# Strassen-like products of a feed-forward layer: two of seven products moved in their order, and PSUM banks shared out as 6 and 2 instead of 5 and 3

## What was changed

The product that is added to both up halves, (a11 - a21) times (b22 - b12), moves from place 5 of the seven to place 3, and those of places 3 and 4 move to 4 and 5; GpSimd forms the weight sums in another order. VectorE reads the moved product's bank after the addition of product 5. The products rotate through six banks (0 to 5) in place of five. The groups of the down projection and the transposes of the first rows have banks 6 and 7 in place of 5, 6 and 7 (the groups of step n = NF + 1 bank 6 alone). The order in which the inputs of a pass are summed and split is changed to suit: input 4 is the last to be split, and the fourth sum of the inputs is written to another block. The number of instructions of each kind stays. Blank lines of the diff are left out.

```diff
--- before.py
+++ after.py
@@ -382,11 +382,11 @@
-SPARE = 5
+SPARE = 6
 A11, A12, A22 = (0, 0), (0, 4), (1, 4)
-SUM_OF = {2: 0, 5: 1, 3: 2, 4: 3}
-SUM_DONE = {2: 2, 3: 1, 4: 3, 5: 4}
+SUM_OF = {2: 0, 3: 1, 4: 2, 5: 3}
+SUM_DONE = {2: 2, 3: 3, 4: 1, 5: 4}
 def pass_of(g):
@@ -419,7 +419,7 @@
-U_ORDER = ((0, 1, 2, 4, 5, 3, 6), (0, 1, 2, 3, 4, 5, 6))
+U_ORDER = (0, 1, 2, 3, 5, 6, 4)
 def weight_items(g, place):
@@ -447,8 +447,8 @@
     uses, bank_of, before = [], {}, {}
     for at, (n, q, j) in enumerate(GROUPS):
         if n == NF + 2 and (q, j) == (0, 0):
-            uses += [("turn", 4 + t, 5 + t % 3) for t in range(4)]
-        uses.append(("group", at, 5 + at % 2 if n == NF + 1 else 5 + at % 3))
+            uses += [("turn", 4 + t, 6 + t % 2) for t in range(4)]
+        uses.append(("group", at, 6 if n == NF + 1 else 6 + at % 2))
         if n == NF + 1:
             uses.append(("turn", q, 7))
     for k, (kind, x, b) in enumerate(uses):
@@ -711,8 +711,8 @@
             return (st_a, st_b)[p][:, 4 * k:4 * k + 4, j * n:j * n + n]
-        U_FROM = ((0, 0), (1, 0), (0, 0), (0, 0), (1, 1), (0, 1), (1, 0))
-        U_SUMS = (0, 0, 2, 4, 0, 1, 3)
+        U_FROM = ((0, 0), (1, 0), (0, 0), (0, 1), (0, 1), (1, 1), (1, 0))
+        U_SUMS = (0, 0, 2, 1, 4, 0, 3)
         def weight_block(g, i):
             if i in SUM_OF:
@@ -1137,9 +1137,9 @@
                 if i == 0:
                     return S["f_x"], g + 1
-                if i == 5:
+                if i == 3:
                     return S["f_p7"], 2 * g + 2
-                return S["f_add"], 5 * g + min(i, 5)
+                return S["f_add"], 5 * g + {1: 1, 2: 2, 4: 3, 5: 4, 6: 5}[i]
             def ffn_product(g, i):
@@ -1147,7 +1147,7 @@
                 n, e = HALF_OF[p], 7 * g + i
                 pe.wait_ge(S["fw_lo"], e + 1)
                 if g % NF == 0:
-                    pe.wait_ge(S["u_lo"], 7 * p + U_ORDER[p].index(i) + 1)
+                    pe.wait_ge(S["u_lo"], 7 * p + U_ORDER.index(i) + 1)
                 if e >= SPARE:
                     pe.wait_ge(*bank_read(*divmod(e - SPARE, 7)))
                 elif i == 2:
@@ -1660,7 +1660,7 @@
                 for e in {3: (0,), 4: (1, 2), 5: (3, 4)}.get(s, ()):
                     weight_hi_ffn(e)
                 if s >= 6:
-                    for i in U_ORDER[0][2 * (s - 6):2 * (s - 6) + 2]:
+                    for i in U_ORDER[2 * (s - 6):2 * (s - 6) + 2]:
                         input_hi(0, i)
             def weights_hi(g, place):
@@ -1671,10 +1671,10 @@
                 if g >= 1:
                     silu(g - 1, 1)
                 if g == NF:
-                    input_hi(1, 5)
+                    input_hi(1, 6)
                 copy_out(g)
                 if g == NF:
-                    input_hi(1, 6)
+                    input_hi(1, 4)
                 if g == NF - 1:
                     input_hi(1, 0)
                 weights_hi(g, 0)
@@ -1696,7 +1696,7 @@
                     input_hi(1, 3)
                 weights_hi(g, 3)
                 if g == NF - 1:
-                    input_hi(1, 4)
+                    input_hi(1, 5)
                 if g == NF + 3:
                     for t in range(4):
                         out_squares(t)
@@ -2067,7 +2067,7 @@
                     dve.wait_ge(S["c_st"], 2 * (4, TILES)[p])
                 else:
                     dve.wait_ge(S["u_sum"], 4 * p + x)
-                    dve.wait_ge(S["u_lo"], 7 * p + x)
+                    dve.wait_ge(S["u_lo"], 7 * p + (1, 2, 4)[x - 1])
                 if x == 0:
                     dve.tensor_tensor(b12, b22, b12, ALU.subtract).then_inc(S["u_sum"], 1)
                 elif x == 1:
@@ -2075,12 +2075,12 @@
                 elif x == 2:
                     dve.tensor_tensor(b21, b21, b11, ALU.subtract).then_inc(S["u_sum"], 1)
                 else:
-                    dve.tensor_tensor(b11, b22, b11, ALU.subtract).then_inc(S["u_sum"], 1)
+                    dve.tensor_tensor(b12, b22, b11, ALU.subtract).then_inc(S["u_sum"], 1)
             def input_lo(p, i):
                 n = HALF_OF[p]
-                dve.wait_ge(S["u_hi"], 7 * p + U_ORDER[p].index(i) + 1)
+                dve.wait_ge(S["u_hi"], 7 * p + U_ORDER.index(i) + 1)
                 dve.tensor_tensor(fu[i][1][:, :, 0:n], staged(p, *U_FROM[i]), fu[i][0][:, :, 0:n].bitcast(F32), ALU.subtract)\
                    .then_inc(S["u_lo"], 1)
@@ -2089,24 +2089,24 @@
                 n, par = HALF_OF[pass_of(g)], g % 2
                 first, x2, x3 = x1[:, 0:n], x23[par][:, 0, 0:n], x23[par][:, 1, 0:n]
                 gate0, gate1 = sg[par][:, 0, 0:n], sg[par][:, 1, 0:n]
-                dst, src = {1: (gate0, first), 2: (x2, first), 3: (x3, x2), 4: (gate1, x3), 6: (x2, x2)}[i]
+                dst, src = {1: (gate0, first), 2: (x2, first), 4: (x3, x2), 5: (gate1, x3), 6: (x2, x2)}[i]
                 dve.wait_ge(S["f_pe"], 7 * g + i + 1)
                 if i < 3:
                     dve.wait_ge(S["f_x"], g + 1)
-                elif i < 5:
-                    dve.wait_ge(S["f_add"], 5 * g + i - 1)
+                elif i < 6:
+                    dve.wait_ge(S["f_add"], 5 * g + i - 2)
                 else:
                     dve.wait_ge(S["f_p7"], 2 * g + 1)
                 dve.tensor_tensor(dst, src, bank((7 * g + i) % SPARE, n), ALU.add).then_inc(S["f_add"], 1)
-            def add_both(g):
+            def add_fourth(g):
                 n, par = HALF_OF[pass_of(g)], g % 2
-                dve.wait_ge(S["f_pe"], 7 * g + 6)
+                dve.wait_ge(S["f_pe"], 7 * g + 4)
                 for x in range(2):
                     dve.wait_ge(S["f_add"], 5 * g + 3 + x)
                     part = x23[par][:, x, 0:n]
-                    dve.tensor_tensor(part, part, bank((7 * g + 5) % SPARE, n), ALU.add).then_inc(S["f_p7"], 1)
+                    dve.tensor_tensor(part, part, bank((7 * g + 3) % SPARE, n), ALU.add).then_inc(S["f_p7"], 1)
             def gated(g, j):
@@ -2210,7 +2210,7 @@
                 if g == NF + 3:
                     add_half(3, 0)
                 if g == NF:
-                    input_lo(1, 5)
+                    input_lo(1, 6)
                 weights_lo(g, 0)
                 if g >= 1:
                     gated(g - 1, 1)
@@ -2218,7 +2218,7 @@
                     input_lo(1, 0)
                     input_sum(1, 1)
                 if g == NF:
-                    input_lo(1, 6)
+                    input_lo(1, 4)
                 pieces_added(g, 0)
                 add_bank(g, 1)
                 if g in (NF + 2, NF + 3):
@@ -2240,30 +2240,30 @@
                     hidden_lo(g - 1, 0)
                 if g == NF - 1:
                     input_lo(1, 2)
-                    input_sum(1, 3)
                 if g == NF + 2:
                     add_half(1, 0)
                 if g == NF + 3:
                     add_half(2, 1)
                 down_lo(g)
-                add_bank(g, 3)
+                add_bank(g, 4)
                 pieces_added(g, 2)
                 if g == NF + 3:
                     add_half(3, 1)
                 if g == NF - 1:
                     input_lo(1, 3)
+                    input_sum(1, 3)
                 weights_lo(g, 3)
                 if g == NF + 3:
                     add_piece(g - 1, 0)
-                add_bank(g, 4)
-                add_both(g)
+                add_bank(g, 5)
+                add_fourth(g)
                 if g == NF + 2:
                     add_half(2, 0)
                 if g == NF + 3:
                     for q in range(1, 4):
                         add_piece(g - 1, q)
                 if g == NF - 1:
-                    input_lo(1, 4)
+                    input_lo(1, 5)
                 if g == NF + 4:
                     out_roots(0, 4)
                 if NF + 4 <= g < NF + 8:
@@ -2437,7 +2437,7 @@
                 a11, a12, a21 = (fraw[g % 2][:, mat, k:k + 4, :] for mat, k in (A11, A12, (1, 0)))
                 a22 = fraw[g % 2][:, 1, 4:8, :]
-                s1, s2, s3, s4 = (sums[g % 2][:, SUM_OF[i], :, :] for i in (3, 2, 5, 4))
+                s1, s2, s3, s4 = (sums[g % 2][:, SUM_OF[i], :, :] for i in (4, 2, 3, 5))
                 pool.wait_ge(S[f"fw_in{g % 2}"], 32 * (g // 2 + 1))
                 if g == 1:
                     pool.wait_ge(S["c_op"], 2 * TILES)
@@ -2446,9 +2446,9 @@
                 pool.tensor_tensor(s1, a21, a22, ALU.add).then_inc(S["fw_sum"], 1)
                 pool.wait_ge(S["fw_sum"], 4 * g + 1)
                 pool.tensor_tensor(s2, s1, a11, ALU.subtract).then_inc(S["fw_sum"], 1)
+                pool.tensor_tensor(s3, a11, a21, ALU.subtract).then_inc(S["fw_sum"], 1)
                 pool.wait_ge(S["fw_sum"], 4 * g + 2)
                 pool.tensor_tensor(s4, a12, s2, ALU.subtract).then_inc(S["fw_sum"], 1)
-                pool.tensor_tensor(s3, a11, a21, ALU.subtract).then_inc(S["fw_sum"], 1)
             def input_sum(p, x):
@@ -2457,7 +2457,7 @@
```

(4 more changed lines are left out.)

## What the kernel has to compute

```python
def rmsnorm(x, g):
    xf = x.astype(jnp.float32)
    y = xf * lax.rsqrt(jnp.mean(xf * xf, axis=-1, keepdims=True) + RMS_EPS)
    return (y * g.astype(jnp.float32)).astype(x.dtype)

def residual_tail(h, oa, ob, g_out_a, g_out_b, w_out, g_ffn, w_gate, w_up, w_down):
    mixed = jnp.concatenate([rmsnorm(oa, g_out_a), rmsnorm(ob, g_out_b)], axis=-1)
    h = h + mixed @ w_out
    u = rmsnorm(h, g_ffn)                       # 1056 x 1024
    return h + (jax.nn.silu(u @ w_gate) * (u @ w_up)) @ w_down   # D_FF = 2816
```

## Baseline

| what | value |
|---|---|
| median of 3 runs | 1370.13 us (1368.15 to 1372.33) |
| the profiled execution, and its span | 1372.33 us, 1369.9 us |
| TensorE matmuls (PE) | 1319.7 us, 96% of the span |
| VectorE (DVE) | 943.0 us, 69%; 8 or 9 tenths in the slices of the FFN |
| ScalarE (ACT), GpSimd (POOL) | 659.9 us (48%), 524.3 us (38%) |
| chain of waits, by engine | PE 78%, DVE 10%, DMA 4%, issue 4% |

### One profiled run, no edit

The page is one execution under the profiler, slowest core; times in us unless marked ns, Lnnn a source line. Parts: engine busy times, 40 slices in busy tenths (PEclk is TensorE's granted clock), DMA queues, the critical chain, the costliest instruction groups (busy, mean ns, idle before and its releaser), DMA issues.

```text
span 1369.9 us, 25904 instructions
## 1 busy us (share of the span) xinstructions
PE 1319.7 (96%) x9497; PEld 1199.9 (88%) x9497; DVE 943.0 (69%) x1899; ACT 659.9 (48%) x1418; POOL 524.3 (38%) x499
## 2 busy tenths in 40 slices
PE   7999999999999899999999999999989999999996
PEld 5989888778887678778899999998989999999996
DVE  6345643332232532368998999999998898899976
ACT  6346564755555553366443444444554433333432
POOL 3045552544434232126544434544342444434300
PEclk9999999999999899999999999999999999999998
DMA  7631115312112353563343333332532444333312
GB/s 208 105 85 36 33 53 164 100 32 82 45 45 79 108 170 125 180 207 101 102 114 108 93 110 106 94 107 78 170 92 78 124 124 154 93 106 96 93 41 76
DMA packets 167235, 141.10 MB, mean 103 GB/s; under 512 B 17280, under 2 KB 143328, under 8 KB 166600
## 3 DMA queue, kind: packets, MB, share of 16 engines
q1 hardware_dynamic: 167112, 139.46, 35.1%
HBM read 116.00 MB, written 23.54 MB: 102 GB/s over the span
## 4 chain that ended last, share of the span: by engine, by line
PE 78%; DVE 10%; DMA 4%; issue 4%; ACT 3%; POOL 1%; SPq 0%; DVEq 0%; ACTq 0%
PE ps L735 23%; PE ps L737 22%; PE ps L736 22%; PE ps L939 3%; DVE fw L2055 2%; DMA x_scratch<-xb 1%; PE ps L869 1%; DMA cb<-c_scratch 1%; PE ps L951 1%; PE ps L816 1%; PE ps L1028 1%; DVE h_lo L2126 1%; DVE y L2149 1%; PE ps L907 1%; DMA ob<-o_scratch 1%
## 5 line engine op out<-in xcount | busy, mean ns | idle before, releaser
L2446 POOL TENSOR_TENSOR sums<-fraw 128x512 f32<-128x512 f32 x44 | 74.3, 1689 | 404.5 <-DMA fraw<-in_w_up 378.3
L735 PE MATMUL ps<-h_hi,dw 128*128 128x272 f32 (+1 forms) x512 | 167.1, 326 | 5.3 <-issue 3.1
L2055 DVE TENSOR_TENSOR fw<-sums,fw 128x512 fp32r<-128x512 f32 x176 | 170.8, 990 | 0.0
L737 PE MATMUL ps<-h_hi,dw 128*128 128x272 f32 (+1 forms) x512 | 166.9, 326 | 0.0
L2402 POOL TENSOR_TENSOR pl_x<-sp_x,ph_x 128x512 fp32r<-128x512 f32 (+5 forms) x120 | 102.2, 865 | 168.5 <-ACT sp_x L1428 167.2
L736 PE MATMUL ps<-h_lo,dw 128*128 128x272 f32 (+1 forms) x512 | 166.0, 324 | 0.0
L1632 ACT ACTIVATE sg<-sg 128x256 f32<-128x256 f32 (+1 forms) x88 | 37.4, 425 | 219.5 <-DVE sg L2100 219.5
L2149 DVE TENSOR_TENSOR y<-y,ps 128x272 f32<-128x272 f32 (+1 forms) x240 | 120.2, 513 | 30.5 <-PE ps L737 28.1
L1592 ACT ACTIVATE fw<-sums 128x512 fp32r<-128x512 f32 x176 | 104.3, 620 | 42.5 <-PE ps L737 38.8
L735 PEld LDWEIGHTS ps<-h_hi,dw 128*128 128x128 f32 x512 | 96.5, 188 | 10.0 <-issue 6.2
L1427 ACT ACTIVATE ph_x<-ps,negc 128x512 fp32r<-128x512 f32 (+5 forms) x120 | 62.9, 524 | 84.3 <-PE ps L951 84.3
(11 more groups left out here) (358 smaller groups left out, 4432.1 us busy)
## 6 DMA issues: line engine op xcount, KB each, us to landing
fraw<-in_w_gate SPq DMA_DIRECT2D x44, 512.0 KB, 4.0
fraw<-in_w_up SPq DMA_DIRECT2D x44, 512.0 KB, 5.3
draw<-in_w_down SPq DMA_DIRECT2D x44, 512.0 KB, 3.7
x_scratch<-xb SPq DMA_DIRECT2D x16, 512.0 KB, 2.8
raw<-in_w_in SPq DMA_DIRECT2D x14, 512.0 KB, 4.0
cb<-c_scratch SPq DMA_DIRECT2D x4, 1312.0 KB, 7.0
xt<-in_x_prompt SPq DMA_DIRECT2D x8, 512.0 KB, 4.4
out<-outb SPq DMA_DIRECT2D x16, 256.0 KB, 3.1
```

Of the source, the lines that this page charges most:

```text
L735: pe.matmul(out, wh, xh, start=start, stop=False)
L737: return pe.matmul(out, wl, xh, start=False, stop=stop)
L2055: dve.tensor_tensor(lo, weight_block(g, i), hi.bitcast(F32), ALU.subtract).then_inc(S["fw_lo"], 1)
L2446: pool.tensor_tensor(s1, a21, a22, ALU.add).then_inc(S["fw_sum"], 1)
```

## Measured

The kernel now needs 0.53% more time.

The changed kernel takes 1375.14 us (median of 13 runs, 1371.8 to 1379.68), the kernel before, timed beside it, 1367.33 us (13 runs). The ratio is 1.0053, 95% interval 1.0041 to 1.0066: 7.2 us slower (0.0053 times 1367.3), between 5.6 and 9.0 us.

What follows compares the result with a forecast made beforehand. TensorE was taken to set the pace in steady steps, with bank waits only where VectorE is behind. The terms, mostly costs of two down banks, were summed to about +2.1 us, giving 1372 us, within 1366 to 1378 us.

Steps and rivals of the forecast that it cites:

- Nearly nothing on the long middle stretch: Steady steps: TensorE runs 320 matmuls in 40 us without a gap, so bank changes were to cost nearly nothing there.
- The start of the feed-forward layer: FFN start: fu2 waits for the moved product's two further additions, about +0.7 us, less the 0.43 us wait before it.
- The change of passes: Between passes: an input sum moved behind the down weights takes 1.2 us off TensorE's wait, most comes back: -0.5 us.
- the turned rows: After 1020.98 us: the second down group needs the last turned row read by VectorE; mostly hidden, +0.7 us.
- The last groups: End of the down projection: two banks cost +0.7 us at one addition, +0.8 us at row additions, +0.7 us in pace.
- the addition where a third group can no longer run ahead: Last groups, addition starting at 1339.61 us: with two banks no third group runs ahead of it, +0.7 us.
- The pace of the groups: Last groups: each 0.44 us addition must end within the next group's 0.76 us; up to 0.1 us on some 12, +0.7 us.
- The additions of two transposed rows to the result: Last groups: two row additions of 1.2 us hold groups up again with two down banks, +0.8 us.
- The strongest other way: Reordering spreads or removes stalls after which the clock falls: some 6 us back, 1364 us; faster by over 0.3% had 0.17.

## Looking back

### Why the prediction was right in its direction and too small in its size

The prediction was a little slower, +2.1 us to 1372 us within 1366 to 1378 us, because two PSUM banks in place of three for the down projection would make TensorE wait for VectorE's additions, with little else changed. The kernel took 1375.1 us, and is 7.2 us slower (5.6 to 9.0). The direction and the mechanism held; the size was off by a factor of three. The terms as they were written add up to +2.7 us, not +2.1 us, and the product that `fu2` waits for lies five places back, not four; neither changes the account. That the time itself fell well inside the range is in part luck: the sum started from 1370.13 us, the median of three runs, and 13 runs of the same kernel have 1367.33 us, from where +2.1 us gives 1369.4 us. And the outcome that was given the highest chance, within 0.3% (0.48), is not the one that came, slower by over 0.3% (0.35).

**The main cause is the lost third bank of the down groups.** With the banks alone changed, in the old order, the kernel was 5.9 us slower (4.0 to 7.9); with two down banks but still five for the products, so that one bank lay idle, 5.7 us. So the sixth product bank gave nothing back in that order that the times show, and the lost third one is the cost. With the third bank taken away only from step 24 of 44 on (steps count from 0, and the second pass begins with step 22), it was 4.4 us (2.9 to 5.7), and in the profiles that kernel loses 2.4 us in steps 26 to 30 and 2.0 us from step 43 to the start of the last transposes, 4.4 us together. Between 1040 and 1120 us the kernel before runs 632 matmuls and the changed one 614; in stretches of a second profile of before, of the changed kernel, of the old banks with the new order, and of the new banks with the old order:

```profile
1040.00:1120.00 80.00, 79.78 (x632) 79.39 (x631) 72.77 (x135) 31.79 (x62) 31.78 (x19) 1.00 0.42 122
```

```profile
1040.00:1120.00 80.00, 77.83 (x614) 77.17 (x613) 75.49 (x129) 31.32 (x59) 33.91 (x20) 1.00 0.39 113
```

```profile
1040.00:1120.00 80.00, 79.78 (x632) 79.38 (x631) 73.34 (x136) 33.76 (x64) 31.08 (x19) 1.00 0.41 118
```

```profile
1040.00:1120.00 80.00, 77.62 (x612) 76.96 (x611) 73.55 (x131) 30.80 (x59) 31.31 (x19) 1.00 0.39 117
```

The clock is full in all four (the 1.00), so the 18 to 20 missing matmuls, at 0.125 us each (40 us over 320) 2.3 to 2.5 us, are waits. The count follows the down banks and not the order.

The Trainium skill, "Perfetto Trace Analysis", section Matmuls, has it that independent groups of matmuls should rotate through different banks, so that the reading of one overlaps the matmuls of the next. The trace agrees, and adds that how many banks it takes depends on how late VectorE is: two were enough where it kept up (320 matmuls in 40 us from 1160 us on), and not where it lagged. The Trainium skill, "Perfetto Trace Analysis", section Matmul Optimizations, asks that all eight banks be used. Here a kernel with a bank idle was as fast (+5.7 us) as one with all eight in use as six and two (+5.9 us), so within the spread of these runs it is their division that counted.

Point by point:

- *"Nearly nothing on the long middle stretch" was the main step that missed.* It holds for steps 31 to 42, 199.44 us before and after. But in steps 26 to 30, early in the second pass, VectorE runs behind: four times it scales a finished result row, in 1.28 us (L2181), before it reads the down groups, and 2.1 us after the start of three of these rows a wait of the changed kernel ends: 0.83 us at 1053.71, and 0.67 us at 1071.23 and 1105.50. Behind the fourth row no such wait comes again. No run took these rows away, so that they are what makes VectorE late is read from the timeline and not tested. Steps 26 to 30 take 86.09 us in place of 83.81 us. I took one stretch at full pace as proof for the whole pass; the margin of the group that waits next had to be read in each step.
- *The start of the feed-forward layer: +0.7 us, less 0.43 us.* Product 2 was to wait longer, for the two further additions of the moved product, and the wait of 0.43 us ahead of product 1 to go. The short wait went, as said, and that for the two further additions was 1.64 us after 1.72, not 0.7 us more: steps 1 and 2 became 0.7 us shorter. But product 4 now needs the input that is split last, and TensorE waits 1.19 us for it in the first step, which I had not seen. Steps 0 to 2 together took 34.5 us after 33.9 us, +0.6 us where I had +0.3 us, by other terms.
- *The change of passes: -0.5 us.* An input sum that moves was to shorten the wait there. The wait of 3.08 us (3.26 us in a second profile of before) fell to 2.68 us, but 0.38 and 0.78 us came beside it, the latter for the same late input. Together with the turned rows, for which I had +0.7 us, steps 22 to 25 took 78.02 us in place of 77.08 us: +0.9 us in place of +0.2 us. When the late input was moved ahead by one place, the waits for it went; at the start of the first pass a wait of 3.03 us came in the next place, at the change of passes none did, and the kernel was as slow (+7.9 us, 5.2 to 10.7).
- *The last groups: +2.2 us.* From the start of step 43 to the start of the last transposes the kernel took 41.96 us after 39.66 and 39.68 us: +2.3 us. The total is right, and the terms in part. At the addition where a third group can no longer run ahead nothing was lost (the wait there is 0.48 us after 0.74 us), but 5 us earlier a wait of 0.83 us is new. The pace of the groups cost 0.3 us where I had 0.7 us. The additions of two transposed rows to the result (1.2 us each, between the groups) cost 1.7 us by waits of 0.47 and 0.75 us and what comes with them, and 1.0 us of this comes off the wait before the last transposes (0.98 us after 2.01 us): 0.7 us net where I had 0.8 us. Behind that shorter wait the clock stayed at 1.00, where in both profiles of before it was lower over the transposes (0.68 in the first), which took 2.84 us in place of 4.13 and 4.50 us.
- *The strongest other way, 1364 us by a steadier clock, did not come.* The kernel before ran at 0.66 and 0.73 of full clock at 1010 and 1025 us in its first profile, but at full clock in its second. So it is there in some executions only, and the changed kernel, at full clock in both places in its profile (1.00), could win it only against those. The first profile of before shows what that can be: steps 22 to 25 took 80.74 us, 3.7 us more than in the second.

Against the second profile of before the stretches up to the last transposes add up to 1.3 (step 0) - 0.7 (steps 1 and 2) + 0.15 (3 to 21) + 0.9 (22 to 25) + 2.3 (26 to 30) + 2.3 (43 on) = 6.2 us, within the 5.6 to 9.0 us measured. In that pair of profiles the faster last transposes and what follows them take 1.4 us off again; how often the kernel before has the low clock there, two profiles can't say. The profile of the changed kernel also starts the feed-forward layer 2.4 us later (630.33 us against 627.89 us). That difference is there by 345 us already, ahead of all that the change touches, and among all profiles the time to the layer spreads by 5 us (625.8 to 630.8 us), so it can't be counted.

The shares of the two parts can't be added: the order alone costs 4.6 us (3.0 to 6.3), the banks alone 5.9 us, both together 7.2 us. With the new order and five banks product 1 waits for the late-read product of the step before (3.03 and 4.14 us); the sixth bank moves this to product 2, where it is 1.64 us or hidden. Steps 0 to 2 took 38.6 us with the order alone, in part by the lower clock behind that wait, 34.5 us with both, and 33.9 us before. So the sixth bank takes off about 4 us of what the new order costs by itself, and its price to the down groups, 2.3 us in steps 26 to 30 and 2.3 us at the end, is higher. With the new order kept, five and three banks are 2.6 us faster than six and two (4.6 against 7.2 us).

### What to carry to other kernels

When banks are shared out anew between two streams of matmuls, look in each stage for the stream whose reader is late, and give the bank to it: a stretch at full pace says that no bank is short there, not that none is short elsewhere. Moving one late operand ahead of another on a VectorE that is behind can move the wait and remove nothing (waits of 1.19 and 1.64 us became one of 3.03 us). A product that is read late holds its bank while others pass: moved forward in the order and read where it was, with five banks, it brought waits of 3.03 and 4.14 us.

### What the runs showed of the hardware

TensorE's clock fell to its lower level (1.2 of 2.4 GHz, granted 0.50) for 3 to 7 us at a time, and not in the same places in two executions of one kernel: near 1010 and 1025 us in one, at neither in the other. The granted clock of 0.50, in the first profile of before:

```profile
1011.00:1013.00 2.00, 2.00 (x11) 2.00 (x11) 1.79 (x4) 0.00 (x0) 0.00 (x0) 0.50 0.00 0
```

Between the start of the feed-forward layer and the last matmul every such fall, in all eight profiles, begins during a wait of TensorE of 1.8 to 4.1 us or within 1.4 us of its end. But not every such wait has one: a wait of 3.23 us at the change of passes, in the kernel with two down banks from step 24 on, and one of 2.01 us before the last transposes, in the kernel with the new order alone, were followed by full clock. Behind the wait of 3.03 us of the kernel with the new order and five banks the clock from 655 to 665 us was 0.66, behind that of 1.64 us in the changed kernel it was 1.00:

```profile
655.00:665.00 10.00, 6.97 (x36) 6.94 (x36) 8.19 (x17) 5.46 (x11) 3.08 (x2) 0.66 0.40 107
```

```profile
655.00:665.00 10.00, 8.36 (x71) 8.19 (x70) 10.00 (x20) 6.33 (x13) 2.63 (x2) 1.00 0.38 105
```

So one profile of each kernel can be off by more than the effect looked for: the spans here differed by 4.3 us with the first profile of before and by 7.4 us with the second, and by their ratio the kernels differ by 7.2 us. The kernel with two down banks from step 24 on has in its profile even a shorter span (1366.3 us) than the second of before (1366.8 us), and over its runs it is 4.4 us slower.
